# Feed-forward blocks of a two-layer decoder step: 512-column prompt products, sample tokens as stationary fp32 in four column groups, rms applied to the results

## The chip, the cores and the metric

The program runs on one core of a Trainium2 chip. A core has a matmul engine (TensorE, PE in the profile; its weight loads are PEld), an elementwise engine (VectorE, DVE), a scalar engine (ScalarE, ACT), a general engine (GpSimd, POOL) and an engine that mostly issues transfers (SyncE, SP). The time is device microseconds of one execution. A matmul holds a stationary operand (up to 128x128) and streams the columns of a moving operand past it; "columns" below are those of the moving operand. Results go to PSUM, eight banks of 512 fp32 columns.

## The reference, cut to what matters

```python
for l in range(2):
    x = x + 0.5 * swiglu(rmsnorm(x, norm_ffn1[l]), gate1[l], up1[l], down1[l])
    x = x + mix(rmsnorm(x, norm_mix[l]))      # conv, pooling, sparse attention, one input and one output projection
    x = x + 0.5 * swiglu(rmsnorm(x, norm_ffn2[l]), gate2[l], up2[l], down2[l])
y = rmsnorm(x, norm_final)
# swiglu(h, wg, wu, wd) = (silu(h @ wg) * (h @ wu)) @ wd
# rmsnorm(x, g) = x * rsqrt(mean(x * x) + eps) * g
```

x has 512 prompt tokens and 32 sample tokens (8 sequences of 4) of width 1024; the feed-forward width is 2816; all is fp32.

## The kernel before

Activations lie transposed: `xT` is 128 partitions x 8 chunks x 544 tokens, the 32 sample tokens last. An fp32 product is made of three products of the fast fp32r type: each operand is split into a rounded part (`w_hi`, `h_hi`, `act_hi`) and the rest (`w_lo`, `h_lo`, `act_lo`), and hi·hi, hi·lo and lo·hi are summed in PSUM (`product`, L1272). Because 544 columns don't fit a bank, each goes out as two matmuls of 272 columns into a pair of banks.

A feed-forward block (`ffn`; there are four, two a layer) goes over the 2816 columns in FB = 11 pieces of 256. Weights come in units of 128x1024 fp32 (512 KB) through three slots `raw`: SP loads, ACT makes `w_hi` (L576), POOL `w_lo` (L832, which frees the raw slot), six split slots. A piece has four units of gate and up (four output tiles, each 8 chunks x 3 x 2 = 48 matmuls) and two of down (eight tiles, each 12 matmuls): 288 matmuls of 272 columns. ACT takes silu of the gate tiles from PSUM, DVE multiplies with the up tiles, ACT and DVE split the result, and DVE adds the down tiles to `xT` (L1036). PE runs gate/up of piece j+1 ahead of down of piece j; only the last down has no such cover.

The norm stands ahead of each block: ACT squares, DVE sums the chunks (L986), PE adds over the partitions with five one-column products (`stats`, L1299), ACT takes the root of a 128x5 tile, DVE its reciprocal (L991), DVE spreads it on a diagonal (L993), PE brings it to all partitions (`spread`, L1307 to L1309), DVE multiplies `xT` by it (L1003), ACT and DVE/POOL split (L600, L1010, L839). Only then does the first product of the block start.

Elsewhere: at the start ACT writes a broadcast table of 2.6 MB to HBM (L649), which attention reads back later. In the mix stage SP issues key and value pages one by one (`pages`, L459 reads the page number, L462 issues) and, between key units 3 to 7, the outputs of k and v (`natural_rows`, L509). Each engine's program loops over the two layers with a hardware loop (`Fori`), so that waits are made on computed counts. The end normalises, transposes back (L1699) and writes y through two staging slots (L824).

Of the kernel before, what the change touches and what calls it, by code (L numbers as in the profile page):

```python
# [31 lines left out]
P = 128  # L32
# [23 lines left out]
           rwin=2, rcnt=32, own_head=8, out_of=16)  # L56
# [8 lines left out]
def shape_constants():  # L65
# [17 lines left out]
    c[:, CO['out_of']:CO['out_of'] + 16] = (pb * 4 + pt)[:, None] == np.arange(16)[None, :]  # L83
    c[P - IH:, CO['head_of']:CO['head_of'] + P] = np.arange(IH)[:, None] == ph[None, :]
# [30 lines left out]
MIX = ['STATS', 'ST'] + Z_TILES[:6] + ['WT'] + [f'IS{n}' for n in range(12)]  # L115
# [45 lines left out]
T_FFN = 1 + 4 + 12 * (FB - 1) + 8  # L161
# [13 lines left out]
def trunk(nc, a):  # L175

    ctx = ExitStack()
    with ctx:
# [28 lines left out]
        act_hi = at("act_hi", [P, 2, TOK], r_cat, F32R)  # L207
        act_lo = at("act_lo", [P, 2, TOK], r_cat + 2 * TOK * 4, F32R)
        srelu = at("srelu", [P, 2, 3, LT], r_cat + 4 * TOK * 4)
        sq = at("sq", [P, 3, TOK], r_cat + 4 * TOK * 4)  # L210
        yst = at("yst", [P, 2, D], r_cat)
        r_sg = region(4 * TOK * 4)
        silu = at("silu", [P, 2, TOK], r_sg)
        gated = at("gated", [P, 2, TOK], r_sg + 2 * TOK * 4)
# [14 lines left out]
        qi = at("qi", [P, 4, TOK], r_qk)  # L229
        kT = at("kT", [P, 4, TOK], r_qk)  # L230
# [23 lines left out]
        work_p = at("work_p", [P, P * (2 + 3 + 4)], region(P * 9 * 4))  # L254
# [6 lines left out]
        rdiag = at("rdiag", [P, 5, P], r_pb)  # L261
        rtok = at("rtok", [P, 5], region(32))
        vecs = at("vecs", [P, DEPTH * 32 + 8], region((DEPTH * 32 + 8) * 4))
        lv = at("lv", [P, 32], region(128))
# [27 lines left out]
        pair = lambda p, rows=P, n=HT: ps[0:rows, 2 * p:2 * p + 2, 0:n]  # L292

# [8 lines left out]
        sq_done, ssum_done, rt_done, rms_done = sem("sq_done"), sem("ssum_done"), sem("rms_root_done"), sem("rms_done")  # L302
        rb_done = sem("rb_done")
# [8 lines left out]
        s_xrow = [sem("xrow0"), sem("xrow1")]  # L312
        zeroed, relx_done, tp_done = sem("zeroed"), sem("relx_done"), sem("tp_done")

        lv_done, st_loaded, pw_loaded, st_done = sem("lv_done"), sem("st_loaded"), sem("pw_loaded"), sem("st_done")
# [21 lines left out]
        out_small, out_tail, y_done = sem("out_small"), sem("out_tail"), sem("y_done")  # L337
# [24 lines left out]
        def norm_no(l, ph):  # L362
            return l * 3 + ph

        TAIL = SEQ - 15
# [8 lines left out]
        def _(sp):  # L374
            def load(l, ph, i, c, dst, src):

                hold(sp, "sp", units_split, unit0(l, ph) + 6 * i + c + 1)
                sp.dma_start(dst, src).then_inc(loaded[c % 3], 16)
# [37 lines left out]
            def x_rows(t):  # L416
                if t >= 2:
                    sp.wait_ge(tiles, t - 1)
# [20 lines left out]
            for t in range(2, 5):  # L439
                x_rows(t)  # L440
# [1291 lines left out]
```

## Time and profile before

| | |
|---|---|
| median of 3 runs | 2591.18 us (2590.73 to 2591.68) |
| the profiled execution | 2589.94 us |
| its span, first to last instruction | 2588.2 us |
| mean granted TensorE clock | 0.961 of full speed |
| PE busy | 93% of the span |
| DVE, ACT, POOL busy | 37%, 29%, 36% |
| DMA | 264.64 MB, mean 102 GB/s |

In the views, a row of the chain of waits is a start, a duration and what the end of the program waited for in that time; "xN" counts instructions. An fp32 matmul that is not fp32r shows as two instructions (two passes). A row of stretches gives the stretch, its length, then busy time and the number of instructions that start in it for PE, PEld, DVE, ACT and POOL (with a line chosen, for PE and PEld), then the granted clock, the DMA share and GB/s.

### The profile page before, as it was taken

How to read it: one execution, taken by the hardware profiler on the slowest of the kernel's cores; microseconds unless marked ns; L12 is line 12 of the kernel's file. 1: busy time of each engine (PE TensorE's matmuls, PEld its weight loads, DVE VectorE, ACT ScalarE, POOL GpSimd, SP SyncE). 2: the span in 40 equal slices, each digit the busy share in tenths (PEclk: the TensorE clock that was granted, in tenths of full speed). 3: DMA queues.
4: the chain of work that ended last, by engine and by line, in shares of the span. 5: the costliest groups of instructions: out<-in, count | busy, mean ns of one | idle time of the engine just before them, and what ended most of it. 6: DMA issues, size and time to landing. Idle time of an engine off the chain costs nothing.

```text
span 2588.2 us, 53036 instructions
## 1 busy us (share of the span) xinstructions
PE 2415.8 (93%) x19355; PEld 2272.3 (88%) x19355; DVE 954.1 (37%) x1714; ACT 758.1 (29%) x1140; POOL 926.5 (36%) x491
## 2 busy tenths in 40 slices
PE   4699999899988999999989999989998999999997
PEld 2699999859965899999989999987896578999996
DVE  2122222469736222222242222244983632222223
ACT  1322222342244332222242222234224433222223
POOL 0433443317600344334434433332562033444331
PEclk6899999899999989999989999989999998999998
DMA  4333332212389322223313323221237942233221
GB/s 89 95 96 96 105 95 73 61 42 80 97 254 294 99 82 81 81 85 94 98 53 106 96 81 96 90 69 50 58 94 213 301 141 63 84 97 97 73 87 45
DMA packets 340192, 264.64 MB, mean 102 GB/s; under 512 B 35086, under 2 KB 291560, under 8 KB 340040
## 3 DMA queue, kind: packets, MB, share of 16 engines
q1 hardware_dynamic: 338512, 260.14, 33.0%
q10 hardware_dynamic: 1032, 2.62, 0.9%
q8 instruction: 78, 1.28, 0.2%
q14 instruction: 58, 0.48, 0.1%
q0 software_dynamic: 512, 0.13, 0.0%
HBM read 253.12 MB, written 9.89 MB: 102 GB/s over the span
## 4 chain that ended last, share of the span: by engine, by line
PE 89%; DVE 3%; DMA 3%; SPq 2%; issue 2%; ACT 1%; DVEq 0%; ACTq 0%; POOLq 0%
PE ps L1276 78%; DMA raw<-in_ffn_gate 2%; PE ps L1538 1%; PE ps L1595 1%; PE ps L1458 1%; PE ps L1637 1%; PE ps L1626 1%; SPq L459 1%; SPq L462 1%; PE ps L1618 1%; PE ps L1556 1%; DVE work_p L1103 1%; PE ps L1380 1%; PE ps L1444 0%; SPq L509 0%
## 5 line engine op out<-in xcount | busy, mean ns | idle before, releaser
L832 POOL TENSOR_TENSOR w_lo<-raw,w_hi 128x1024 fp32r<-128x1024 f32 (+1 forms) x336 | 794.1, 2379 | 1510.6 <-ACT w_hi L576 1505.7
L1276 PE MATMUL ps<-h_hi,w_hi 128*128 128x272 f32 x3904 | 805.0, 291 | 60.4 <-DVE h_lo L1010 57.9
L1276 PE MATMUL ps<-h_lo,w_hi 128*128 128x272 f32 x3904 | 802.1, 289 | 0.8 <-DVE cat L1185 0.8
L1276 PE MATMUL ps<-h_hi,w_lo 128*128 128x272 f32 x3776 | 779.1, 288 | 0.0
L1276 PEld LDWEIGHTS ps<-h_hi,w_hi 128*128 128x128 f32 x3904 | 611.4, 190 | 63.2 <-DVE h_lo L1010 58.7
L1276 PEld LDWEIGHTS ps<-h_lo,w_hi 128*128 128x128 f32 x3904 | 615.2, 190 | 2.6 <-DVE h_hi L1214 1.7
L1276 PEld LDWEIGHTS ps<-h_hi,w_lo 128*128 128x128 f32 x3776 | 596.6, 190 | 0.0
L576 ACT ACTIVATE w_hi<-raw 128x1024 fp32r<-128x1024 f32 (+1 forms) x336 | 342.1, 1041 | 243.2 <-DMA raw<-in_ffn_gate 210.8
L1024 DVE TENSOR_TENSOR gated<-ps,silu 128x544 f32<-128x544 f32 x88 | 63.8, 724 | 917.7 <-PE ps L1276 917.7
L1036 DVE SCALAR_TENSOR_TENSOR xT<-ps,xT 128x544 f32<-128x544 f32 x352 | 255.0, 725 | 266.3 <-PE ps L1276 264.9
L1276 PE MATMUL ps<-act_hi,w_hi 128*128 128x272 f32 x1408 | 292.7, 289 | 9.5 <-DVE act_lo L1029 9.5
L1276 PE MATMUL ps<-act_lo,w_hi 128*128 128x272 f32 x1408 | 292.0, 289 | 0.0
L1276 PE MATMUL ps<-act_hi,w_lo 128*128 128x272 f32 x1408 | 289.0, 286 | 0.0
L623 ACT ACTIVATE act_hi<-gated 128x544 fp32r<-128x544 f32 x88 | 53.6, 651 | 634.3 <-PE ps L1276 598.8
L1276 PEld LDWEIGHTS ps<-act_hi,w_hi 128*128 128x128 f32 x1408 | 220.2, 189 | 10.3 <-issue 10.3
L1276 PEld LDWEIGHTS ps<-act_lo,w_hi 128*128 128x128 f32 x1408 | 222.1, 189 | 0.0
L1276 PEld LDWEIGHTS ps<-act_hi,w_lo 128*128 128x128 f32 x1408 | 221.6, 189 | 0.0
L617 ACT ACTIVATE silu<-ps 128x544 f32<-128x544 f32 x88 | 55.1, 626 | 342.9 <-PE ps L1276 342.9
L1538 PE MATMUL ps<-cst,kp 128*128 128x128 f32 x512 | 71.1, 293 | 21.0 <-DMA kp<-in_cache_k 21.0
L1538 PEld LDWEIGHTS ps<-cst,kp 128*128 128x128 f32 x512 | 60.2, 150 | 30.1 <-issue 26.7
L753 ACT ACTIVATE keysT<-ps 128x512 f32<-128x512 f32 x96 | 55.5, 597 | 91.7 <-PE ps L1538 91.6
L1126 DVE MAX8 top<-work_s 32x8 f32<-32x1032 f32 x64 | 78.4, 1225 | 10.1 <-DVE work_s L1122 1.1
(214 smaller groups left out, 1629.7 us busy)
## 6 DMA issues: line engine op xcount, KB each, us to landing
raw<-in_ffn_gate SPq DMA_DIRECT2D x88, 512.0 KB, 3.7
raw<-in_ffn_up SPq DMA_DIRECT2D x88, 512.0 KB, 3.8
raw<-in_ffn_down SPq DMA_DIRECT2D x88, 512.0 KB, 3.4
kp<-in_cache_k SPq DMA_DIRECT2D x128, 256.0 KB, 3.2
vp<-in_cache_v SPq DMA_DIRECT2D x128, 256.0 KB, 4.1
raw<-in_w_in SPq DMA_DIRECT2D x48, 512.0 KB, 3.6
raw<-in_w_o SPq DMA_DIRECT2D x16, 512.0 KB, 5.7
kipages<-in_cache_kidx SPq DMA_DIRECT2D x128, 32.0 KB, 1.7
```

The lines of the kernel that those rows point to most:

```text
L459: page = sp.value_load(pt_sb[0:1, at_:at_ + 1], min_val=0, max_val=last_page)
L462: sp.dma_start(dst[:, q, :], src[l, page, :, :]).then_inc(s, 16)
L576: act.activation(w_hi[:, c % 6, 0:n], raw[:, c % 3, 0:n], ACT.Copy).then_inc(units_hi, 1)
L617: act.activation(halves(silu[:, m, :]), pair(m), ACT.Silu).then_inc(silu_done, 1)
L623: act.activation(act_hi[:, m, :], gated[:, m, :], ACT.Copy).then_inc(acthi_done, 1)
L753: act.activation(dst, ps[:, RING_BANKS[RING_NO[name] % NRB], 0:n], ACT.Copy).then_inc(ring_act, 1)
L832: pool.tensor_tensor(w_lo[:, c % 6, 0:n], raw[:, c % 3, 0:n], w_hi[:, c % 6, 0:n].bitcast(F32), ALU.subtract).then_inc(units_split, 1)
L1024: dve.tensor_tensor(halves(gated[:, m, :]), pair(2 + m), halves(silu[:, m, :]), ALU.mult).then_inc(gu_done, 1)
L1036: dve.scalar_tensor_tensor(halves(xT[:, c, :]), pair(c % 4), 0.5, halves(xT[:, c, :]), ALU.mult, ALU.add).then_inc(x_updates, 1)
L1126: dve.max(top8[0:32, 0, :], work_s[:, :]).then_inc(topk, 1)
L1276: ins = pe.matmul(out[:, hf, :], w, x[:, HT * hf:HT * (hf + 1)], start=first and w is w0 and x is xh, stop=last and w is w1)
L1538: ins = pe.transpose(ps[:, bank, P * c:P * (c + 1)], kp[slot][:, q, P * c:P * (c + 1)], ident)
```

## The change

- Feed-forward, prompt: `wide` replaces `product`. Each of the three products is one matmul of 512 columns into one bank: 144 a piece.
- Feed-forward, sample tokens: `hs` (x times gain, 32 tokens) is the stationary operand, in plain fp32, and the raw weight unit streams past it, four chunks at once in four column groups of 32 (`sample_up`, 8 products of 128 columns a unit); for down, `s_act` is stationary and four products of 256 columns run a unit (`sample_down`), accumulating in bank 7 over the whole block. PE reads `raw` now, and SP waits for it (`s_read`) before it loads the slot again. ACT moves the four partial sums to SBUF, PE adds and transposes them with `same_row` (`sample_turn`), DVE and ACT do scale, silu and product on 128x32 tiles.
- rms: `h` is x times gain, without rms, split as soon as the block before has added a chunk. The sum over partitions is one product with ones over 512 + 32 columns (`square_sum`), queued after the first two gate tiles; the root and the reciprocal are now taken on the 128x544 tile `rms`; DVE multiplies gate and up tiles by it (two operations more a tile pair, silu from SBUF).
- `act_hi` and `act_lo` have two buffers, and DVE splits piece j+1 before it adds down of piece j; the last down has its operands early.
- ACT splits the first three weight units of a block before the squares; at the very start it does the splits of `xT` and the squares before it writes the broadcast table.
- The two-layer loop is unrolled on all engines; all five tiles of x are loaded at once; y has five staging slots and is scaled on its way out; `natural_rows` moves from SP to POOL, after POOL's pooling work.

```diff
-                for c in range(KC):
-                    act.wait_ge(normed_done, norm_no(l, ph) * KC + c + 1)
-                    act.activation(h_hi[:, c, :], normed[:, c % 4, :], ACT.Copy, ...)
+            def split_x(l, ph, xready, early=True, sample=None):
+                for c in range(KC):
+                    act.wait_ge(x_updates, xready - (KC - 1 - c if early else 0))
+                    act.activation(h_hi[:, c, 0:SEQ], xT[:, c, 0:SEQ], ACT.Copy, scale=gain(l, ph, c)).then_inc(hhi_done, 1)
+                    if c % 2:
+                        act.activation(normed[:, c // 2, 0:SEQ], xT[:, c, 0:SEQ], ACT.Copy, scale=gain(l, ph, c)).then_inc(gained, 1)
+                    if c == 0 and sample is not None:
+                        act.wait_ge(hs_x, sample)
+                    square(k, c)
...
+            def root(k, bank):
+                act.wait_ge(sum_mm, k + 1)
+                act.activation(rms[:, 0:SEQ], ps[:, bank, :], ACT.Sqrt, scale=1.0 / D, bias=epsb[:, 0:1])
+                act.activation(rms[:, SEQ:TOK], ps[:, bank + 1, 0:32], ACT.Sqrt, ...).then_inc(root_done, 1)
...
+            def recip(k):
+                dve.wait_ge(root_done, k + 1)
+                dve.reciprocal(rms[:, :], rms[:, :]).then_inc(rms_done, 1)
...
+            def wide(bank, w0, w1, xh, xl, first, last):
+                for w, x in ((w0, xh), (w0, xl), (w1, xh)):
+                    ins = pe.matmul(ps[:, bank, :], w, x, start=first and w is w0 and x is xh, stop=last and w is w1)
...
+                def sample_up(i, j, c, m):
+                    for r in range(2):
+                        for q in range(4):
+                            ins = pe.matmul(ps[32 * q:32 * q + 32, 6, P * m:P * (m + 1)], hs[:, 4 * r + q, :], rows[:, 4 * r + q, :], start=r == 0, stop=r == 1)
+                    ins.then_inc(s_read, 1)
+                def sample_down(i, j, c, m, last=False):
+                    for q in range(4):
+                        ins = pe.matmul(ps[32 * q:32 * q + 32, 7, 0:2 * P], s_act[:, m, :], raw[:, c % 3, 256 * q:256 * q + 256], start=False, stop=last)
+                    ins.then_inc(s_read, 1)
+                def sample_turn(i):
+                    for m in range(4):
+                        ins = pe.matmul(ps[:, 6, 32 * m:32 * m + 32], s_sb[:, m, :], C('same_row'), start=True, stop=True)
...
+                first_tiles(range(6))
+                pe.wait_ge(hs_done, l * 2 + f + 1)
+                for m in range(3):
+                    sample_up(None, 0, m, m)
+                first_tiles(range(6, KC))
+                square_sum(norm_no(l, ph), 4)
+                pe.matmul(ps[:, 7, 0:2 * P], zero[:, 0:P], zero, start=True, stop=False)
+                sample_up(None, 0, 3, 3)
+                up_tile(None, 0, 2, 2)
+                sample_turn(0)
+                up_tile(None, 0, 3, 3)
...
+                def step(j, buf, final):
+                    sample_up(j + 1, j, 6, 2)
+                    up_tile(j + 1, j, 4, 0)
+                    sample_up(j + 1, j, 7, 3)
+                    up_tile(j + 1, j, 5, 1)
+                    sample_down(j, j, 8, 0)
+                    sample_down(j, j, 9, 1)
+                    up_tile(j + 1, j, 6, 2)
+                    sample_turn(j + 1)
+                    up_tile(j + 1, j, 7, 3)
+                    sample_up(j + 2, j, 10, 0)
+                    down(j, j, 8, buf, range(4), DOWN_BANK)
+                    sample_up(j + 2, j, 11, 1)
+                    down(j, j, 8, buf, range(4, KC), DOWN_BANK)
```

## Rows read from the trace of the kernel before

**Rows 1.** The page: the chain that ended last, by line.
```profile
PE ps L1276 78%; DMA raw<-in_ffn_gate 2%; PE ps L1538 1%; PE ps L1595 1%; PE ps L1458 1%; PE ps L1637 1%; PE ps L1626 1%; SPq L459 1%; SPq L462 1%; PE ps L1618 1%; PE ps L1556 1%; DVE work_p L1103 1%; PE ps L1380 1%; PE ps L1444 0%; SPq L509 0%
```
**Rows 2.** Stretches: first feed-forward block, key steps, end of the program.
```profile
84.60:484.80 400.20, 397.81 (x3158) 397.59 (x3159) 102.28 (x144) 101.66 (x126) 158.02 (x69) 0.99 0.30 89
...
711.00:750.00 39.00, 31.15 (x376) 24.76 (x378) 12.44 (x44) 17.75 (x40) 5.58 (x10) 0.91 0.77 240
...
2561.70:2588.20 26.50, 9.97 (x56) 9.03 (x56) 8.19 (x13) 12.54 (x16) 0.00 (x0) 0.69 0.22 84
```
**Rows 3.** Stretches of L1276 alone: 272-column products at full and at half clock.
```profile
100.00:460.00 360.00, 360.00 (x2882) 360.00 (x2881) 1.00 0.32 95
84.62:90.20 5.58, 5.58 (x24) 5.58 (x25) 0.50 0.34 98
```
**Rows 4.** Chain of waits in the mix stage: start, us, what (instructions are fp32 passes).
```profile
557.15 1.85 PE ps L1458 x6
...
783.33 1.01 PE ps L1556 x32
784.34 0.86 PE ps L1595 x8
...
832.19 0.99 PE ps L1607 x8
```
**Rows 5.** DVE and ACT groups, one row a shape: busy us, mean ns of one.
```profile
L1206 DVE RECIPROCAL stat<-stat 128x2 f32<-128x2 f32 x32 | 5.3, 166 | 2.5 <-ACT probs L783 2.5
...
L991 DVE RECIPROCAL rtok<-rtok 128x5 f32<-128x5 f32 x7 | 1.3, 191 | 15.6 <-ACT rtok L594 15.6
...
L1036 DVE SCALAR_TENSOR_TENSOR xT<-ps,xT 128x544 f32<-128x544 f32 x352 | 255.0, 725 | 266.3 <-PE ps L1276 264.9
...
L588 ACT ACTIVATE sq<-xT 128x544 f32<-128x544 f32 x56 | 36.4, 657 | 102.8 <-DVE xT L1255 49.9 <-DVE xT L1036 36.5 <-DVE xT L1061 15.3
L600 ACT ACTIVATE h_hi<-normed,lv 128x544 fp32r<-128x544 f32 x48 | 33.3, 741 | 25.0 <-DVE normed L1003 25.0
```
**Rows 6.** Transfers: weights, us to landing; chain at the start; the table's issue.
```profile
raw<-in_ffn_gate SPq DMA_DIRECT2D x88, 512.0 KB, 3.7
...
32.85 47.53 DMA raw<-in_ffn_gate
...
24.13 1.27 ACTq L649 DMA_DIRECT2D bias_by_distance<-tp_sb  x1
```
**Rows 7.** Chain of waits: last down of the first block, then the norm ahead of mix.
```profile
467.94 3.64 PE ps L1276 x29
...
473.94 10.80 PE ps L1276 x84
...
488.10 1.68 DVE sq L986
489.82 2.28 PE ps L1299 x10
...
495.90 0.73 DVE normed L1003
```
**Rows 8.** Chain of waits: from output projection to second block; between the layers.
```profile
904.08 0.73 DVE xT L1255
...
914.96 1.05 PE ps L1276 x3
...
1316.18 0.74 DVE xT L1036
...
1329.21 0.82 PE ps L1276 x2
```
**Rows 9.** SP's queue in the key steps.
```profile
718.80 3.97 SPq L462 DMA_DIRECT2D kp<-in_cache_k  x4
723.17 0.94 SPq L509 DMA_DIRECT2D out_k_prompt<-kn_stage  x1
724.20 0.38 SPq L509 DMA_DIRECT2D out_v_prompt<-vn  x1
```

More of the change, by code:

```diff
@@ L462, in pages @@
                     sp.dma_start(dst[:, q, :], src[l, page, :, :]).then_inc(s, 16)
[L464 removed]
+            for l in range(DEPTH):
                 ffn(l, 0)
@@ L576, in hi, with square @@
                 act.activation(w_hi[:, c % 6, 0:n], raw[:, c % 3, 0:n], ACT.Copy).then_inc(units_hi, 1)
-            AHEAD = 3
-            def squares(k, xready, early=True, ahead=None):
+            def square(k, c):
+                if c >= 3:
+                    act.wait_ge(ssum_done, k * (KC - 1) + c - 2)
+                slot = 1 + c % 2 if c else 0
+                act.activation(sq[:, slot, :], xT[:, c, :], ACT.Square).then_inc(sq_done, 1)
+            def split_x(l, ph, xready, early=True, sample=None):
+                k = norm_no(l, ph)
@@ new lines, in split_x, with squares, final_x @@
+                    square(k, c)
+            def squares(k, xready, sample):
+                act.wait_ge(hs_x, sample)
+                for c in range(KC):
+                    act.wait_ge(x_updates, xready - (KC - 1 - c))
+                    square(k, c)
+            def final_x(xready):
+                act.wait_ge(hs_x, 2 * DEPTH)
+                for c in range(KC):
+                    act.wait_ge(x_updates, xready - (KC - 1 - c))
+                    act.activation(yT[:, c, :], xT[:, c, :], ACT.Copy, scale=gain(DEPTH, 0, c)).then_inc(hhi_done, 1)
+                    square(3 * DEPTH, c)
@@ L640, in ffn, with sample_sums @@
-                squares(norm_no(l, ph + 1), x0(l, ph + 1), ahead=None if f else (l, 1, 512))
-            squares(0, X_START, early=False)
+                        act.activation(act_hi[:, buf, m, :], gated[:, m, :], ACT.Copy).then_inc(acthi_done, 1)
+                def sample_sums(i, units):
+                    act.wait_ge(s_read, sample_units(l, ph, 0, 0) + units)
+                    act.activation(s_sb[:, :, :], ps[:, 6, :].rearrange("p (m n) -> p m n", m=4), ACT.Copy).then_inc(s_moved, 1)
@@ L854, in _ @@
             pool.sem_inc(units_split, RAW_SLOTS)
-            with pool.Fori(0, DEPTH) as l:
+            for l in range(DEPTH):
                 ffn(l, 0)
@@ L1004, in norm @@
-                    if c % 2 and l is not None:
-                        low(l[0], l[1], k, c - 1)
-            def low(l, ph, k, c):
-                dve.wait_ge(hhi_done, k * KC + c + 1)
-                dve.scalar_tensor_tensor(h_lo[:, c, :], normed[:, c % 4, :], lv[:, 8 * ph + c:8 * ph + c + 1],
-                                         h_hi[:, c, :].bitcast(F32), ALU.mult, ALU.subtract).then_inc(h_ready, 1)
+                        dve.wait_ge(h_odd if c % 2 else h_ready, k * (KC // 2) + c // 2 - 1)
@@ new lines, in up_tile @@
+                def up_tile(i, j, c, p):
+                    split_ready(l, ph, j, c)
+                    if i is not None:
+                        pe.wait_ge(gr_done if p < 2 else up_done, s0 + 2 * i + p % 2 - 1)
+                        if p < 2:
+                            pe.wait_ge(x_updates, xb + 8 * i - 9 + p)
+                    wh, wl = halves_of(c)
+                    for k in range(KC):
+                        ins = wide(p, wh[:, k, :], wl[:, k, :], h_hi[:, k, 0:SEQ], h_lo[:, k, 0:SEQ], k == 0, k == KC - 1)
+                    ins.then_inc(tiles, 1)
```

515 lines of the change are left out of this document (308 added, 207 removed).

## The prediction

> **What bounds the kernel now.** I read the chain of waits by line first: one helper's matmuls are 78% of it [rows 1]. The stretches say the same: in a feed-forward block PE is busy 397.8 of 400.2 us, while DVE and ACT work a quarter of it and POOL 40% [rows 2]. So a block costs what PE needs to get its matmuls through, and the question is what one costs. In 360 us 2882 start, 124.9 ns each, at full clock [rows 3]. Their 272 columns at 2.4 GHz are 113.3 ns, so 11.6 ns are something else. Two rows say what. At half clock, 24 or 25 start in 5.58 us [rows 3], 223 to 233 ns, which holds 272 columns at 1.2 GHz (226.7): no excess. And four small fp32 products (eight passes of 16 columns, each with its own load of 128 weight columns) take 0.99 us, 124 ns a pass [rows 4]. I read 124 to 125 ns as a floor set by loading 128 weight columns: with 272 columns the kernel sits on it.
>
> **Prompt products.** 4 blocks x 11 pieces x 288 = 12672 products of 272 columns become 6336 of 512. Before: 12672 x 0.1249 = 1582.8 us. After: 512 columns are 213.3 ns, over the floor, so the load is hidden. What is left per pass I take from the 512-column passes of L1595: two passes, four groups side by side, 0.86 us against 0.853 of columns [rows 4], 3 ns. 6336 x 0.2163 = 1370.5, a gain of 212.3. No row shows an fp32r product of 512 columns. Bounds: 213.3 ns (nothing on top, 19 us better) and 124.9 x 512/272 = 235.1 ns (excess grows with the columns, 119 us worse). I take 216.3, because the half-clock row and L1607 speak for a floor.
>
> [...]
>
> **Sample tokens.** New on PE, per piece. `sample_up`: 8 fp32 products in four groups are 4 passes of 128 columns at two cycles, 4 x (106.7 + 3) = 0.44 us. L1556 has the same form: 8 passes in 1.01 us, 0.853 of columns and 0.16 for changing the array's shape [rows 4]; L1458 shows 0.13 the same way (6 passes of 344 columns are 1.72, the row 1.85). Going in and out I take 0.2: 0.64 a unit, four units 2.56. `sample_down`: two units side by side, 4 passes of 256 columns, 0.865 + 0.2 = 1.07. `sample_turn`: 8 passes of 32 columns with full weight loads, 8 x 0.124 = 0.99, by L1607. Together 4.62 us, x 44 = 203.3. Bounds: no cost of shape changes, 5 x 0.2 x 44 = 44 us less; twice that, 44 more. Per block also the sum over partitions (2 passes of 512 and two small, 0.98), clearing bank 7 (0.43) and two transposes (0.22): 1.63, x 4 = 6.5. So products and samples nearly cancel: -212.3 + 203.3 + 6.5 = -2.5 us. The steady loop brings almost nothing; what is gained is gained at the seams.
>
> [...]
>
> **Last down.** PE stands from 471.58 to 473.94, 2.36 us, since the operands of the last down are split only after its gate and up [rows 7]. With two buffers they are ready a piece early: -9.4 for four blocks. Next late is bank 0 for the following block; the adds are 0.73 each against 1.3 a down tile, so it holds.
>
> **The reciprocal.** Two elements a partition take 166 ns, five take 191 [rows 5]: 8.3 ns an element. On 544 elements that is 0.15 + 544 x 0.0083 = 4.7 us, not the 0.7 of an ordinary operation on this shape. In a feed-forward block this queues on DVE behind the root and ahead of the gate tiles. From the end of `square_sum`: root 1.05, reciprocal 4.8, two scalings 1.5, silu 0.8, moving the sample sums 0.85: 9.0 us until `sample_turn` may start. PE has meanwhile the clearing, a `sample_up` and one tile (24 x 0.216 = 5.19): 6.3. So PE stands 2.7 us a block, +10.8. If the reciprocal were an ordinary operation: 0.
>
> **The seams.** (a) Between the layers: PE stands from 1316.2 to 1329.2 [rows 8]. Now the splits of x run beside the last down, one chunk each 1.7 us on ACT (1.5 copies of 0.70 and a square of 0.66) [rows 5] against 1.3 of PE a chunk, and PE's first tiles take 1.3 a chunk again. By the eighth chunk ACT is at about 17 us from the start of the last down, PE asks for it at 20. So 13.0 go, and 1.5 of the time at half clock that follows an idle PE (as in rows 3, there 2.7): -14.5. (b) Output projection to second block, twice: 10.9 us [rows 8]. Here the splits can't start early, because `h_hi` still holds the projection's operands. PE starts after 2.2 us (an add, `sample_h`, a low part) and then follows ACT: done with the first tiles at 17.1 against 12.3 unhindered, so 4.8 of waiting are left: -6.1 each, -12.2. (c) Ahead of mix, twice: from the sum of squares to the first normed chunk 6.1 us [rows 7]. The new path is 1.9 (512 columns at half clock) + 1.05 + 4.8 = 7.8. The sums themselves get about 1.4 faster, since POOL's splits no longer stand beside them (L986 took 1.68 there, 0.72 elsewhere): +0.5 each, +1. (d) The end: 26.5 us [rows 2]. The transposes start before the sum, the scaling is in the copy out, no store waits for a slot; but DVE and ACT lag PE by 4 us, and behind that stand transposes 4, sums 2, root and reciprocals 1, copies and last tiles 6, store 2.7: 17.8, -8.7. (e) The start. The first weights need 47.5 us to land, beside a 2.6 MB table that was issued at 24.13 and is written as long as that [rows 6]. Now ACT first does eight chunks of splits and squares (13 us), so the table goes out at about 32, with the weights rather than ahead of them. Its packets then end 8 us later; the first unit may slip ahead of them, the second can't: between 0 and +9, I take +5.
>
> **The key steps.** SP sets the pace: four page issues take 4.0 us and a pair of outputs 2.4 more before the next pages (723.17 to the next unit) [rows 9]. Five such pairs a layer leave SP; on POOL they queue behind the pooling work, where nothing waits until the first value pages 40 us on. 12 us can't all be won: the DMA share is 0.77 over these 39 us [rows 2], so at least 30 remain. I take -8 a layer, -16; bounds 0 and -9 each. **Unrolling** turns counts computed before each wait into constants. That helps PE only where its queue runs dry, in mix; no row has it alone. Between 0 and -10 a layer, I take -3: -6.
>
> **Raw slots.** A slot is now free only when PE has read it. The tightest: the second down unit is loaded after `sample_up` of the third gate/up unit and read two tiles (10.4 us) later; a unit lands 3.7 us after issue [rows 6]. Costed at nothing; the cover is gone once landing takes over 10 us. DVE gets 4 more operations a piece, about 3 us in 35; nobody waits.
>
> **Sum.** -2.5 - 9.4 + 10.8 - 14.5 - 12.2 + 1 - 8.7 + 5 - 16 - 6 = -52.5. Against the profiled execution, 2589.9 us: 2537.4; the median of the runs stands 1.2 higher: 2538.
>
> **Rivals.** (1) The excess over the columns is proportional (the stream itself runs at 0.459 ns a column at full clock): 235.1 ns, +119, 2657 us, slower. For it: every fp32r row fits it too, and the fp32 passes that show no excess ask for data at half the rate. Against it: that L1607, with hardly any columns, gives the same 124 ns. It decides from 224.6 ns a product on (52.5 us over 6336 products). Chance 0.07. (2) The 11.6 ns are fixed per product: 224.9 ns, +54.5, 2593, no change. Chance 0.09. (3) Shape changes cost 0.4 rather than 0.2, or PE waits for raw slots about 1 us a piece: +44, 2582. Chance 0.08. (4) The seams and mix give more (unrolling at its bound, no penalty at the start, cheap shape changes): about 2490. Chance 0.08. (5) The column groups don't run side by side: +300; L1556 rules it out, under 0.01. The forecast's own case has 0.68.
>
> **Range and chances.** From the fixed-excess case down to the gains at their bounds: 2500 to 2594. A measurement here can tell about 0.2% from no change, 5.2 us. Faster by more: the forecast's case, (4), and most of (3), 0.80. Same: (2) for a part, 0.07. Slower: (1), the rest of (2) and (3), 0.13.
>
> **What would show it.** Products of 512 columns starting every 216 ns, a piece of 35.8 us against 36.0 before; `sample_up` 0.6 us; a reciprocal of 4.7 us and a PE gap of 2 to 3 us before the first `sample_turn` of each block; no gap between the layers; key steps 8 us shorter; the first product some 5 us later. The prediction is wrong if the interval is near 225 or 235, or if tiles wait for `raw`.

## The result, and the profile after

| | before | after |
|---|---|---|
| median | 2591.43 us (4 runs beside those of after) | 2653.53 us (2648.43 to 2655.75, 4 runs) |
| profiled execution, its span | 2589.94, 2588.2 us | 2653.38, 2651.5 us |
| granted clock, mean | 0.961 | 0.968 |

The ratio is 1.0238, interval [1.0225, 1.0251]: slower by 2.4%, where I had forecast 2538 us and a range up to 2594. The page of after has the chain by line (for before [rows 1]). PE's products still make most of it: `wide` (L1418) in place of `product` in the blocks, with `sample_up` (L1439), `sample_down` (L1448) and `sample_turn` (L1456) beside it, and `product` (L1391) in the mix stage.

```profile
PE ps L1418 56%; PE ps L1391 16%; PE ps L1439 4%; PE ps L1728 2%; PE ps L1448 2%; DMA raw<-in_ffn_gate 2%; PE ps L1456 1%; PE ps L1785 1%; PE ps L1648 1%; PE ps L1827 1%; PE ps L1816 1%; PE ps L1808 1%; DVE rms L1049 1%; PE ps L1746 1%; SPq L483 1%
```

I cut both traces at the same places: the first prompt product of each feed-forward block and the last of its last down. The stretches (stretch, length, busy time and count of PE, PEld, DVE, ACT, POOL, clock, DMA share, GB/s): of before, the first block and the mix stage behind it;

```profile
84.62:485.95 401.33, 398.96 (x3168) 398.74 (x3168) 103.41 (x145) 102.49 (x127) 159.15 (x70) 0.99 0.30 89
485.95:914.96 429.01, 389.11 (x3267) 324.12 (x3265) 253.16 (x539) 160.56 (x299) 141.16 (x104) 0.95 0.45 136
```

and of after, the first block, mix, the third block and the end:

```profile
92.40:524.80 432.40, 429.40 (x2559) 329.11 (x2560) 133.79 (x206) 103.23 (x143) 161.46 (x71) 0.99 0.30 87
524.80:937.10 412.30, 380.23 (x3238) 314.54 (x3236) 248.95 (x527) 154.70 (x290) 145.79 (x113) 0.96 0.44 136
...
1364.90:1792.21 427.31, 424.99 (x2560) 326.08 (x2559) 141.91 (x216) 110.05 (x153) 157.32 (x69) 1.00 0.30 88
...
2634.24:2651.50 17.26, 9.46 (x52) 7.92 (x50) 6.44 (x10) 8.50 (x12) 0.00 (x0) 0.79 0.34 130
```

From these and the same cuts in the second layer comes the account of the 63.3 us between the two spans:

| | forecast | measured |
|---|---|---|
| start to first product (84.62 to 92.41) | +5 | +7.8 |
| inside the four blocks (401.33, 400.90, 401.88, 401.19 to 432.40, 427.57, 427.31, 427.80) | -1.1 | +109.8 |
| last down to second block of the layer, twice (429.01, 429.04 to 412.30, 414.23) | -33.2 | -31.5 |
| between the layers (13.36 to 0.23) | -14.5 | -13.1 |
| end (26.90 to 17.26) | -8.7 | -9.6 |
| sum | -52.5 | +63.4 |

So every line outside the blocks came out within 3 us of its forecast, and of the miss of 116 us 111 lie inside the blocks, where PE is busy 425 to 429 us of 427 to 432 (before [rows 2]: 397.8 of 400.2). A piece takes 38.44 us in the steady loop where it took 36.0 and I had summed 35.8:

```profile
200.00:238.44 38.44, 38.44 (x234) 29.44 (x233) 11.62 (x19) 8.96 (x12) 14.33 (x6) 1.00 0.31 88
```

PE never waits in it; its instructions simply take longer than I said. And one tile of gate or up, 24 products of 512 columns, at full clock (the stretch of L1418 alone, as [rows 3] for 272 columns; columns PE, PEld, clock, DMA, GB/s):

```profile
126.29:132.05 5.76, 5.76 (x24) 4.42 (x24) 1.00 0.40 111
```

That is 240 ns a product with its edges; inside a tile they start 228 to 236 ns apart, 230.7 on average over all the prompt products of a block, not the 216.3 of my sum. At half clock (granted 0.50), in the first tile of the program, they start 427 ns apart, 0.833 ns a column, as the 272-column products of before do there at 227: twice the 0.417 ns that the third program below shows for a column at full clock, with nothing on top. Three more readings. The first: the stand before the last down [rows 7] has not gone, it has moved. The chain of after at 497 us shows `sample_down` of the last piece (L1448) asking for `s_act`, which DVE makes out of the up tile that PE has only just finished, with nothing queued between:

```profile
494.85 2.81 PE ps L1418 x12
...
497.68 0.70 DVE gated L1088
...
498.47 1.15 DVE gated L1091
499.62 0.15 DVE s_act L1106
499.77 0.14 issue
499.91 0.64 PE ps L1448 x8
```

It is as long as before: PE has nothing to do for 2.25 us (2.36 in [rows 7]), and from start to start of the products around it 2.66 us pass in both kernels. It costs more than that. In the first and the third block of after PE runs at half clock for 3.4 us right behind it; before, that followed one of the four stands, in the third block. The first row is of after, the second of before:

```profile
500.80:504.20 3.40, 3.40 (x10) 2.64 (x9) 0.91 (x2) 0.62 (x2) 1.27 (x1) 0.51 0.37 77
...
1718.90:1722.00 3.10, 3.10 (x15) 3.10 (x15) 0.72 (x1) 0.66 (x1) 0.00 (x0) 0.50 0.00 0
```

Each such stretch costs 1.4 to 1.6 us. Which stands it follows is not regular: with the same stand in all four blocks it is the first block alone in the run on the key steps below, and the second and fourth in the run with another pitch.

The second: the reciprocal is indeed long (by the groups; the two small ones are in [rows 5]), but shorter than forecast:

```profile
L1049 DVE RECIPROCAL rms<-rms 128x544 f32<-128x544 f32 x6 | 21.3, 3552 | 97.6 <-ACT rms L623 97.6
```

and PE stands before the first `sample_turn` of a block for 0.5 us, not 2.7; its row among the instructions of L1456 says `ACT s_sb L648: 2.0, 4`, 2.0 us in four times. The third: at the start PE waits for raw weights as before, and then once more: in the chain, a landing that ends at 77.25 (43.20 us, where [rows 6] have 47.53), and a second wait of 10.32 us.

```profile
34.05 43.20 DMA raw<-in_ffn_gate
...
77.33 1.06 ACT w_hi L584
78.39 10.32 another core or an unknown queue
88.73 1.06 ACT w_hi L584
```

### The profile page after: what moved, and what is told of

Its sections match the earlier page's. It is cut to its first block, busy times and chain, and to the rows that moved or that the text cites. A ratio compares the mean times of both kernels' runs of the same rounds, so it can differ in the third digit from the quotient of the medians.

```text
span 2651.5 us, 46719 instructions
## 1 busy us (share of the span) xinstructions
PE 2497.5 (94%) x16829; PEld 1958.5 (74%) x16829; DVE 1082.5 (41%) x1948; ACT 782.1 (29%) x1233; POOL 938.1 (35%) x511
## 4 chain that ended last, share of the span: by engine, by line
PE 89%; DVE 4%; DMA 2%; ACT 2%; SPq 1%; issue 1%; another core or an unknown queue 0%; POOL 0%; DVEq 0%; ACTq 0%; POOLq 0%
PE ps L1418 56%; PE ps L1391 16%; PE ps L1439 4%; PE ps L1728 2%; PE ps L1448 2%; DMA raw<-in_ffn_gate 2%; PE ps L1456 1%; PE ps L1785 1%; PE ps L1648 1%; PE ps L1827 1%; PE ps L1816 1%; PE ps L1808 1%; DVE rms L1049 1%; PE ps L1746 1%; SPq L483 1%
## 5 line engine op out<-in xcount | busy, mean ns | idle before, releaser
L1418 PE MATMUL ps<-h_hi,w_hi 128*128 128x512 f32 x1408 | 573.4, 407 | 63.2 <-issue 58.5
L1418 PE MATMUL ps<-h_hi,w_lo 128*128 128x512 f32 x1408 | 557.7, 396 | 0.0
L1418 PE MATMUL ps<-h_lo,w_hi 128*128 128x512 f32 x1408 | 557.4, 396 | 0.0
L1418 PEld LDWEIGHTS ps<-h_hi,w_hi 128*128 128x128 f32 x1408 | 265.7, 189 | 156.2 <-issue 97.8
L1418 PEld LDWEIGHTS ps<-h_hi,w_lo 128*128 128x128 f32 x1408 | 265.7, 189 | 61.8
L1418 PEld LDWEIGHTS ps<-h_lo,w_hi 128*128 128x128 f32 x1408 | 266.1, 189 | 55.2
L1418 PE MATMUL ps<-act_hi,w_hi 128*128 128x512 f32 x704 | 285.5, 406 | 0.0
L1418 PE MATMUL ps<-act_lo,w_hi 128*128 128x512 f32 x704 | 276.3, 392 | 0.0
L1418 PE MATMUL ps<-act_hi,w_lo 128*128 128x512 f32 x704 | 275.4, 391 | 0.0
L1391 PE MATMUL ps<-h_hi,w_hi 128*128 128x272 f32 x1088 | 217.1, 291 | 14.5 <-DVE h_lo L1062 12.2
L1391 PE MATMUL ps<-h_lo,w_hi 128*128 128x272 f32 x1088 | 216.3, 290 | 0.8 <-DVE cat L1289 0.8
L1391 PE MATMUL ps<-h_hi,w_lo 128*128 128x272 f32 x960 | 200.0, 290 | 0.0
L1391 PEld LDWEIGHTS ps<-h_hi,w_hi 128*128 128x128 f32 x1088 | 168.6, 190 | 16.7 <-issue 13.5
L1391 PEld LDWEIGHTS ps<-h_lo,w_hi 128*128 128x128 f32 x1088 | 168.8, 191 | 2.6 <-DVE h_hi L1318 1.7
L1418 PEld LDWEIGHTS ps<-act_hi,w_hi 128*128 128x128 f32 x704 | 132.7, 188 | 43.8 <-issue 18.0
L1418 PEld LDWEIGHTS ps<-act_hi,w_lo 128*128 128x128 f32 x704 | 132.9, 189 | 29.5
```

Of the source, the lines that this page charges most:

```text
L1391: ins = pe.matmul(out[:, hf, :], w, x[:, HT * hf:HT * (hf + 1)], start=first and w is w0 and x is xh, stop=last and w is w1)
L1418: ins = pe.matmul(ps[:, bank, :], w, x, start=first and w is w0 and x is xh, stop=last and w is w1)
```

## The experiments

**What a product costs by itself.** The theory under test is the forecast's: the 11.6 ns over the columns of a 272-column product are a floor set by the weight load. The rivals are a price that goes with the columns, and a fixed one. A program with nothing but matmuls can tell them.

```diff
+            for g, c, w, x, s, e in terms(10, P):          # w0*hi, w0*lo, w1*hi over 8 chunks, as in wide
+                mm(ps[:, g % 6, :], w, x[:, c, 0:SEQ], start=s, stop=e)
+            # (cut) 384, 448, 320, 256, 128 columns; 64 and 32 stationary columns; one moving chunk; pitch 512; zeros; ...
```

It computes nothing of the model; the comments are mine.

> A program of its own, which leaves out the whole computation: TensorE alone runs stretches of 120 to 240 fp32r products at full clock, each stretch with another size or shape, and in the last one all other engines work beside it. If the excess of the changed kernel's products (about 231 ns for 213.3 ns of columns) is a floor set by the load of 128 weight columns, as I forecast, 256 and 128 columns take about 124 ns both, 384 take 163, and 512 take 216 here, where nothing else runs; only in the last stretch they would take 231. If the stream itself is slower than one column a cycle, the time goes with the columns, 0.45 to 0.46 ns each: 128 take 59, 256 take 117, 384 take 175, 512 take 233. If each product pays a fixed price, the differences between sizes are 0.417 ns a column with 12 to 18 ns on top of each. A stationary operand of 64 or 32 columns shortens a product only if the load is the cause. Another bank each time, another pitch, zeros as data and one stationary operand for all tell whether bank, pitch, data or weights carry the excess: the one that does goes to 213 to 216, the others stay.

Each stretch runs from the first product of a form to the first of the next, with 240 products in it, 144 for 448 and 320 columns, 192 in the last (the counts of the view are one or two over). In this order: pairs of 272 as before; 512; 384; 448; 320; 256; 128; then 512 columns on 64 and on 32 stationary columns; with one moving chunk for all; with a chunk of a tensor of pitch 512 each; with zeros; and with busy DVE, ACT, POOL and transfers beside it.

```profile
50.50:80.25 29.75, 29.75 (x241) 1.00 0.00 1
80.25:135.97 55.72, 55.72 (x242) 1.00 0.00 1
135.97:178.11 42.14, 42.14 (x241) 1.00 0.00 1
178.11:207.23 29.12, 29.12 (x145) 1.00 0.00 1
207.23:228.35 21.12, 21.12 (x145) 1.00 0.00 1
228.35:256.88 28.53, 28.53 (x242) 1.00 0.00 1
256.88:283.63 26.75, 26.75 (x242) 1.00 0.01 1
283.63:338.96 55.33, 55.33 (x242) 1.00 0.00 1
338.96:393.91 54.95, 54.95 (x241) 1.00 0.00 1
...
449.62:504.07 54.45, 54.45 (x241) 1.00 0.00 1
504.07:558.47 54.40, 54.40 (x241) 1.00 0.00 1
558.47:612.87 54.40, 54.40 (x241) 1.00 0.00 0
...
752.67:797.25 44.58, 44.58 (x193) 1.00 0.26 101
```

Divided: 124.0 ns for 272 columns, 232.2 for 512, 175.6 for 384, 202.2 for 448, 146.7 for 320, 118.9 for 256, 111.5 for 128. Less 0.4167 ns for each column (the third program below has it: 55.8, 115.8 and 215.8 ns for 128, 272 and 512 columns of bf16) the excess is 10.7, 18.9, 15.6, 15.5, 13.4 and 12.2 ns for the first six, in that order, and 58 for 128. So a floor exists, but at 111 ns, and only 128 columns touch it: 256 and 272 are well above it, and 512 carries as much excess as they do and more. The floor theory is dead. The last stretch is 232.2 as well: the other engines and the transfers add nothing. One moving chunk gives 226.9, pitch 512 and zeros 226.7; another bank each time 232.2 and one stationary operand 232.1 (both not shown), fewer stationary columns 230.5 and 229.0. The excess has two parts, and one depends on where the operand lies.

**The same in the kernel.** One size changed:

```diff
-                for w, x in ((w0, xh), (w0, xl), (w1, xh)):
-                    ins = pe.matmul(ps[:, bank, :], w, x, ...)
+                    for a0, a1 in ((0, SEQ),) if begin or end else ((0, 256), (256, SEQ)):
+                        ins = pe.matmul(ps[:, bank, a0:a1], w, x[:, a0:a1], start=begin, stop=end)
```

> The changed kernel with 120 of the 144 products of a piece cut into two of 256 columns. Floor by the weight load: 2 x 124.5 = 249 ns for a pair against 231 for one of 512, +18 ns x 5280 = +95 us, about 2748. Cost in proportion to the columns: 2 x 117.5 = 235, +4 ns x 5280 = +21 us, about 2675. Fixed price of 18 ns a product: +95 us too, so this run tells the proportional case from the others, and the stretches of sizes tell the others apart.

2681.5 us (one run), +28 us against 2653.5: 5.3 ns for each of 5280 pairs. The floor theory (+95) is refuted in the kernel too. The proportional one had named +21. But its figure is met for another reason, and the first program's rows say which: two of 256 columns are 2 x 118.9 = 237.8 ns against 232.2, 5.6 more. The same rows exclude a strictly proportional price, which would give 256 columns 116.1. This run alone doesn't show a fixed price either, which would have cost more than 5.3 ns a pair: the 512 columns that it cuts carry the address part as well, as the next two programs show.

**Where the operand lies.** First a second program, one operand of 512 columns shifted by bytes, with other small questions beside it:

> A program of its own that leaves out the whole computation: TensorE alone, one stretch of about 96 products for each form. The first such program gave 226.7 ns for 512 columns where the moving operand started at the same distance past a multiple of 512 bytes each time, and 228 to 236, mean 232.2, where that distance went from chunk to chunk (a pitch of 544 columns). If the distance itself counts, the stretches at 0, 32, 64, 128, 256, 384 bytes differ by up to 9 ns among themselves. If only the step from one distance to another counts, all of them stay at 226.7 and the stretch with two operands in turn at 0 and 128 bytes goes to about 232. If 0.443 ns a column is the stream's own pace, 272 columns from one distance take 120.4, and pairs of 272 or of 256 and 288 that all start at multiples of 512 bytes take 241 together, against 248 for the pairs of the kernel before. On what I read as a floor: a plain fp32 pass of 16 columns at about 124 ns and an fp32r product of 16 columns at 111 or less would say that the 124 ns of L1607 belonged to plain fp32 passes and was no floor of the 272-column product; both at 111 would say that L1607 was slowed by something else. Reciprocal: if each element costs 6.5 ns, 272 elements take 1.8 us and 544 take 3.6; if the 8.3 ns of the small ones hold, 2.3 and 4.6. One group of eight products in four column groups between tiles of 24: 0.44 us if changing the shape is free, 0.6 to 0.65 by what the changed kernel's trace shows.

From 0, 32, 64, 128, 256, 384 and 512 bytes: 227.2, 233.4, 229.0, 232.3, 226.7, 233.3, 226.8 ns. So the place counts, but here 0 was good and 128 bad, while in the first program 128 had been good. There the stationary operand had lain at 128 too. A third program shifted both, and ran bf16 beside fp32r:

> A third program of its own that leaves out the whole computation: 96 products for each form, TensorE alone. Both tensors start at a multiple of 512 bytes; stretches shift the stationary operand by 0, 128, 256 or 384 bytes and the moving one by 0 or 128. In the two programs before, 512 columns took 226.7 ns where both lay at the same distance past a multiple of 256 bytes, and 232 to 233 where they lay 128 bytes apart. If the difference between the two addresses counts, 0/0, 128/128, 256/0 and 384/128 take 226.7 and 128/0, 0/128, 256/128, 384/0 take 232. If only the moving operand's own address counts, all with a moving operand from 0 take 227 and all from 128 take 232. 272 columns: 120.4 if 0.443 ns a column is all there is, 125 if something fixed stands beside it even at the best address. bf16 tells whether the pace is the engine's or that of this type: 512 columns at 216 and 272 at 116 say that the 0.443 ns a column belong to fp32r; 227 and 120 say that they belong to TensorE at full clock.

96 products a stretch (PE, clock, DMA). 512 columns with stationary/moving operand from 0/0, 0/128, 128/0, 128/128 and 256/0 bytes past a multiple of 512; then 272 columns from 0/0 and from 128/0; 384 from 0/0; bf16 with 512 and 272.

```profile
54.48:76.26 21.78, 21.78 (x97) 1.00 0.00 0
76.26:98.65 22.39, 22.39 (x97) 1.00 0.00 1
98.65:121.05 22.40, 22.40 (x97) 1.00 0.00 1
121.05:142.83 21.78, 21.78 (x97) 1.00 0.00 1
142.83:164.59 21.76, 21.76 (x97) 1.00 0.00 0
231.16:243.19 12.03, 12.03 (x97) 1.00 0.00 0
255.22:267.37 12.15, 12.15 (x98) 1.00 0.01 1
267.37:284.26 16.89, 16.83 (x98) 1.00 0.00 1
284.26:304.76 20.50, 20.44 (x94) 1.00 0.00 0
304.76:315.88 11.12, 11.12 (x97) 1.00 0.01 1
```

226.9 ns where the two addresses differ by a multiple of 256 bytes, 233.3 where by 128 (256/128 and 384/0 give 233.3 as well, 384/128 226.8): it is the difference that counts. At the good distance 272 columns take 125.3, 384 take 173.5 (start to start), 512 take 226.8: 12.0, 13.5 and 13.5 ns over the columns (256 columns from 0 bytes took 119.9 in the second program, 13.2 over), nearly the same for every size: a fixed price. bf16 pays 2.5: 215.8 start to start for 512 (two records are missing in that stretch), 115.8 for 272, 55.8 for 128 (not shown), so that a column costs 0.4167 ns from each of these sizes to the next; the 113.3 and 213.3 ns of my sum are 272 and 512 times that. So the price belongs to fp32r: 12 to 13.5 ns a product, and up to 6.5 more at 512 columns by address (1.3 at 272). Whether it comes with the moving or with the stationary operand no run separates. One number stays open: good and bad addresses in turn average 230.1 in the second program, where the walking ones of the first gave 232.2.

In the kernel the gate and up products are the ones with a walking address (chunks of 544 columns); those of down have a pitch of 512:

```diff
+        x_hi = at("x_hi", [P, KC, SEQ], r_hhi, F32R)
+        x_lo = at("x_lo", [P, KC, SEQ], r_hlo, F32R)
-                        ins = wide(p, wh[:, k, :], wl[:, k, :], h_hi[:, k, 0:SEQ], h_lo[:, k, 0:SEQ], ...)
+                        ins = wide(p, wh[:, k, :], wl[:, k, :], x_hi[:, k, :], x_lo[:, k, :], ...)
```

> The changed kernel with the split input of the feed-forward blocks kept at a pitch of 512 columns rather than 544, so that every gate and up product's moving operand starts at the same distance past a multiple of 512 bytes. If the address is what makes the gate and up products 232 ns where those of down are 227, 96 products a piece get 5.5 ns shorter: 4224 x 5.5 = -23 us, 2630. Rival: the difference comes from eight chunks in a row against two (more distinct operands), not from the address: then no change, 2653.

2642.97 us, ratio to before 1.0201 [1.0181, 1.0221] against 1.0238 for the changed kernel: about 10 us, so the address is real, but it is 10 and not 23. The trace says why. In the steady loop a piece falls from 38.44 to 38.21 us only (44 x 0.23 = 10), and the distances from start to start within its tiles now read, in ns, after a group of sample products: 341, 240, 235, 234, 236, 224, 231, 235, 229, 232, 231, then 227, 226, 227 ... to the end. So of the ten products behind the first, nine are slow whatever the address. That is a price of the sample products, and I had none for it. It is not one of the column groups alone: behind `sample_turn`, plain fp32 on the whole array, the same trace has 317 and then 229, 233, 236, 224, 231, 236, 228, 233, 231. The product ahead takes 233 there, though, and 318 ahead of a group.

**What a sample group costs.** The second program has 24 products of 512 columns and one group of eight in column groups, eight times in turn:

```profile
477.93:527.93 50.00, 50.00 (x324) 1.00 0.00 1
```

6.28 us a turn from the second on (start to start of the groups; the first has no group ahead of it), less 24 x 0.2268 = 5.44: 0.84 us for a group, against 0.64 in my sum. The group by itself takes 0.57 from its first start to the next product's (its columns are 0.43), about 0.2 are the longer products on either side (318 and 341 ns), the rest is the slow nine. Inside the group a round of four starts every 110 ns for 106.7 of columns; the first takes 134, and from the last to the next product it is 222. Counted the same way in the trace of the pitch run, a group of `sample_up` costs 0.838 us, the pair of `sample_down` 1.265 and `sample_turn` 0.945; with four groups a piece that is 5.56 us. Reciprocals in this program: 126 ns for 2 elements, 894 for 128, 1794 for 272, 3294 for 512:

```profile
L245 DVE RECIPROCAL junk<-loads 128x512 f32<-128x512 f32 x2 | 6.5, 3294 | 0.0
...
L245 DVE RECIPROCAL junk<-loads 128x128 f32<-128x128 f32 x2 | 1.7, 894 | 0.0
```

6.25 ns an element, not 8.3. A question it didn't answer cleanly: its plain fp32 passes of 16 columns ran mostly at half clock (213 ns), at full clock they started 112 ns apart.

**The last down.** The wait taken away by giving PE other work:

```diff
-                    if final:
-                        sample_down(j + 1, j, 10, 0)
-                    else:
+                    if not final:
                         sample_up(j + 2, j, 10, 0)
                     down(j, j, 8, buf, range(4), DOWN_BANK)
                     if final:
+                        sample_down(j + 1, j, 10, 0)
                         sample_down(j + 1, j, 11, 1, last=True)
```

> The changed kernel, but in the last step both products of the samples' down stand behind the first four down chunks, so that PE has 5.5 us of down tiles while DVE makes the samples' operand. Theory: the stand of 2.67 us at that place is all there is, and one change of shape less: -2.9 us a block, -11 us in all, 2642. Rival: the wait only moves, since bank 7 is read and turned after that for the first down chunks of the next piece; then 0 to -4 us.

2638.32 us, ratio 1.0183 [1.0166, 1.0200]: 14 us less than 1.0238. Its four blocks, cut as above, take 427.84, 425.19, 423.3 and 425.2 us: 4.6, 2.4, 4.0 and 2.6 less, the large ones where half clock had followed the stand; no block of this kernel has it there. In the chain there PE runs through:

```profile
488.81 2.09 PE ps L1418 x9
490.90 0.81 PE ps L1456 x8
491.71 9.33 PE ps L1418 x40
```

So the stand is gone, not moved, and what I had expected of it (11 us) was short by about what the two stretches at half clock took (3 us).

**The start.** The order on ACT turned back:

```diff
-            split_x(0, 0, X_START, early=False)
             act.wait_ge(tiles, 7)
             ... (table to SBUF and to HBM)
+            split_x(0, 0, X_START, early=False)
```

> The changed kernel, but ACT copies and writes the 2.6 MB table before it splits x, as the kernel before did. Theory: the late table is what holds the first weight units up, so the first product starts 7 to 8 us earlier (at 85 rather than 92.4) and the time falls by as much, to 2646. Rival: the five tiles of x loaded at once take the 8 us, or the splits on ACT do; then the start stays at 92 and the time at 2653.

2643.78 us, ratio 1.0205 [1.0188, 1.0222], and the first product starts at 83.04 rather than 92.41. The late table was the whole loss at the start, and a little more. The second weight unit follows the table's last packet: the packets end at 78.82 us in before, 87.47 in after and 76.50 here, and ACT starts on that unit at 80.41, 88.73 and 78.32. The second wait is gone from the chain:

```profile
33.83 43.07 DMA raw<-in_ffn_gate
76.98 1.06 ACT w_hi L584
...
78.30 1.13 POOL w_lo L879
```

**The key steps.** `natural_rows` as before, on SP between the key units (the function moved back from POOL, and `if u < 8: natural_rows(u - 3)` in SP's loop).

> The changed kernel with the outputs of k and v issued by SP among the key steps again, as before the change. By my forecast the move was worth 8 us a layer, so this kernel takes 2653 + 16 = 2669, and the key steps between units 3 and 7 last about 39 us instead of 31. Rival: the transfers' share of the engines holds the steps up, whoever issues them; then the time stays within 4 us of 2653.

2655.86 us, ratio 1.0250 [1.0233, 1.0267]: 2 to 3 us over the changed kernel, within the overlap of the intervals. In the traces, from the last of the first four pooling products (L1668, L1478 before) to the last product of the output projection, this kernel takes 244.9 and 245.7 us in the two layers, the changed one 241.4 and 244.3, the one before 249.8 and 251.6. So the move is worth 2 to 3 us by the times and 5 by the traces, not 16; the 11 us that stand between this kernel and the one before must come from what else changed there. The unrolled loops are the only candidate I know, but no run had them alone.

**The products as before, all else as after.** If the reading is right, the seams and not the products are worth having. The sample tokens go back into pairs of 272 columns; the separate products of the samples go.

```diff
-                        ins = wide(p, wh[:, k, :], wl[:, k, :], h_hi[:, k, 0:SEQ], h_lo[:, k, 0:SEQ], ...)
+                        ins = product(pair(p), wh[:, k, :], wl[:, k, :], h_hi[:, k, :], h_lo[:, k, :], ...)
-                    sample_up(...); sample_down(...); sample_turn(...)
-                        dve.tensor_tensor(silu[:, m, :], ps[:, m, :], rms[:, 0:SEQ], ALU.mult)
+                        dve.tensor_tensor(halves(silu[:, m, :]), pair(m), halves(rms[:, :]), ALU.mult)
```

> The changed kernel with the feed-forward products of the kernel before: pairs of 272 columns with the sample tokens in them, no products of the samples by themselves; rms on the results, the two buffers of the split activations, the unrolled loops and the new seams stay. Theory: the products are what lost, the seams what won. A piece goes back from 38.44 to 36.0 us (44 x 2.44 = -107), the stand before the last down goes (-15, by the run that moved it), and the 1.6 us a block for sums and turns of the samples (-5): 2653.5 - 127 = 2526, about 2.5% faster than the kernel before. Rival: the longer DVE and ACT work on 544 columns (two scalings more a pair of tiles) or the reciprocal comes to the front as soon as the products are short again: then a piece is over 36.3 us and the time over 2540.

> The same, with the table written before ACT splits x. The changed kernel gained 9.7 us by that. Theory: the weights' landing is the limit at the start in both, so the same 7 to 10 us: about 2518. Rival: with more columns to split, ACT reaches the first weight unit later and some of it is lost: 2522 to 2526.

2536.53 us, ratio 0.9779 [0.9760, 0.9798], and with the table first 2525.26 us, 0.9741 [0.9725, 0.9757]: both faster than the kernel before, the second by 2.6%. The first block and the mix stage of the first of them, to be read against the two of before above:

```profile
92.63:494.92 402.29, 401.77 (x3172) 400.98 (x3172) 133.90 (x181) 97.04 (x121) 165.97 (x71) 0.99 0.32 92
494.92:909.14 414.22, 382.72 (x3238) 315.19 (x3237) 248.23 (x526) 154.26 (x289) 146.17 (x113) 0.95 0.45 139
```

The block is back (402.3 against 401.3 and 432.4), a piece takes 36.08 us, the mix stage keeps its gain (414.2 against 429.0). It came 10 us short of my 2526: 3.5 are the 0.08 us that a piece takes over the 36.0 of before, the rest (the stand valued at 15 us, the extras of the samples) I have not taken apart. DVE and ACT with their longer work never come to the front.

**The mends together.** Pitch, last down and table in one kernel.

> The changed kernel with the three mends together: pitch of 512, both down products of the samples behind four down chunks in the last step, table first. If the three are independent the gains add: 10 + 15 + 10 = -35, 2619, still 1% slower than the kernel before, since 144 products at 229 ns and 5.2 us for the samples are 38.2 us a piece against 36.0.

2620.34 us, ratio 1.0106 [1.0088, 1.0123]: the three gains add, and the form with 512 columns is still 1% behind the kernel before, and 95 us behind the pairs with the same seams.

## Why the prediction was wrong, step by step

- **What bounds the kernel**: right. PE is busy 425 of 427 us in a block after, and 399 of 401 before; nearly all the loss is in what its instructions cost.
- **The cost of a product**: this step failed. "I read 124 to 125 ns as a floor set by loading 128 weight columns" put two unlike things together: the 124.9 ns of [rows 3], and four small products in [rows 4], whose 0.99 us I divided by eight. The trace of before could have told me: but for the first, which takes 132 ns, the passes of L1607 start 112 ns apart (from 832.12 to 832.92 us), as those of L1456 do in after, and the rest of the 0.99 is going in and out. The floor is 111 ns (111.5 for 128 columns of fp32r, 112 for a pass of 16). The 272-column product never touched it. Its 11.6 ns are a fixed price of an fp32r product (12 to 13.5), which 512 columns pay too: 226.8 instead of 216.3, 6336 x 10.5 = 66 us. The address of the chunks added 10 us, as the pitch run measured.
- **The rivals**: (2), a fixed price, had the mechanism, and its 224.9 ns was 2 ns low. (3) had the size of the shape changes: 0.84 less 0.44 is the 0.4 a group that it had for my 0.2, and its +44 us were 41; no tile waits for a raw slot. I priced them one at a time, and both held: +54.5 and +44 together are 2636. (1) had nearly the time, 2657, but for a wrong reason: 128 columns would have taken 59 ns and 256 columns 117.5, where 111.5 and 118.9 were measured. I gave (2) 0.09 and (1) 0.07 because L1607 seemed to speak for the floor, a row that I had not taken apart. A hint the other way was in [rows 3]: a load slows with the clock (the 16-column passes of the second program went from 112 to 213 ns), so a floor of 124.9 ns would have been 250 at half clock, and the products stood at 227 there.
- **The 3 ns on top of 512 columns**: taken from the plain fp32 passes of L1595 (0.86 us against 0.853). bf16 pays as little in the third program (115.8 and 215.8 ns, 2.5 over the columns), fp32r doesn't (125.3 and 226.8).
- **Sample tokens**: 4.62 us a piece forecast; with 144 products at 226.7 the 38.21 us of the kernel with the mended pitch leave 5.56. Over 44 pieces that is 41 us more. The mis-sized term is what it costs to go into a group and out of it: 0.4 us rather than 0.2, four times a piece in `sample_up` and once in `sample_down` (5 x 0.2 = 1.0; `sample_turn` cost 0.95 for my 0.99). The products on either side are longer by the 0.2 that I had, but the group itself takes 0.57 rather than 0.43, and nine products behind it are slow. Together 0.9 us a piece. Side by side the four column groups lose 3 ns in 107, and the loss is at the group's ends.
- **Last down**: "they are ready a piece early: -9.4". The operands were, but that of the new product of the samples in that place was not. The stand is 2.25 us where it was 2.36, and half clock follows it in two blocks instead of one (1.5 us): about +1 instead of -9.4. I had costed `sample_down` and not asked, for its last call, what is queued between its operand and it. Moving it gave 14 us.
- **Reciprocal**: 3.55 us, where I had 4.7 from two points (2 and 5 elements) that were too near each other, and 0.5 us of standing instead of 2.7, since the tile that covers it is also longer: +2.0 for +10.8.
- **These together**: 66 + 10 + 41 + 10.5 - 9 = 118.5 us inside the blocks, against a miss of 111. Part of the 7.5 over is that groups of the samples stand three together at a block's start (chain: `1373.36 1.45 PE ps L1439 x48`, 0.48 each and one way in and out for three), which saves 3 us in the four blocks; the rest stays unexplained.
- **Seams**: right in every line of the table, in part by luck. Between the layers 0.23 us are left of 13.36. Ahead of the second block PE starts 2.3 us after the projection's last product starts, as I wrote, from 11.2, and the waiting of 4.8 us that I put behind it is not there (a stretch at half clock is: the granted clock is 0.79 from 937 to 945 us, which costs 1.7): -17.6 us for the two layers up to the block's first product, for my -12.2. The key steps gave less than I said (next point), so that the line of -31.5 for -33.2 holds two errors that cancel.
- **Key steps and unrolling**: -16 and -6 forecast, -16 measured from the pooling products to the end of the output projection, so 6 short. The shares were further off: the move of the outputs gave 5 of its 16 at most, and the other 11 have no run of their own.
- **Start**: +7.8 for the +5 taken, in the bounds; the mechanism (the table's packets behind which the weights wait) is shown by the run that turned the order back and by where the packets end: 8.65 us later than before, where I had 8.
- **Raw slots**: costed at nothing, and no tile waits for `raw` in the steady loop, where PE is busy all the 38.44 us.

## What to carry to other kernels

A price per instruction that is argued from one size has to be looked for in at least two other sizes, and a short burst divided by its count holds the way in and out as well. Merging matmuls saves only what each pays beyond its columns, here 12 ns of 125; taking 32 columns out of them into an instruction form of their own cost more (5.6 us a piece) than it saved (3.3). When a change has parts at the seams and parts in the steady loop, judge them apart: here the seams, the mix stage's own gains among them, were worth 2.6% without the new products.

## What the runs showed of the hardware that I had not expected

- An fp32r product at full clock costs its columns plus 12.0 to 13.5 ns from 256 columns on, whatever the data, the bank or the other engines do, at the best address (226.8, 173.5, 125.3 ns for 512, 384, 272; 119.9 for 256); bf16 2.5 (215.8, 115.8, 55.8 ns for 512, 272, 128); a pass of plain fp32 with 512 columns starts every 429 ns, 2.3 over twice the 213.3 ns of 512 columns (first program). At half clock the fp32r price is not seen (427 for 512 columns, 227 for 272). Where it comes from was not found.
- If the start addresses of the stationary and the moving operand differ by an odd multiple of 128 bytes, 512 columns take 233.3 instead of 226.8 ns (232.3 in the second program); by 64 bytes 229.0, by 32 233.4. A pitch of 512 columns in place of 544 gave the changed kernel 10 us. With 64 or 32 stationary columns less of it is left (230.5, 229.0 against 232.2 over mixed addresses).
- Behind plain fp32 products, in column groups or on the whole array, the first fp32r product of 512 columns takes 317 to 341 ns, and most of the next ten are 2 to 14 ns slower than those after them.
- The stretch at half clock (3.4 us, 1.4 to 1.6 us lost) comes behind some stands of 2.25 us and not behind others of the same length, in the same kernel.
- A reciprocal on DVE takes 6.25 ns an element (894 ns for 128, 3294 for 512).
